# Key weights of the next layer in units of 512 rows and 512 columns, with partial sums added through the identity

## The chip, the cores and the metric

The kernel runs on one core of one Trainium2 chip. The metric is device time of one execution in microseconds; the profiler's span (first to last instruction) is a little shorter. All data are float32.

## What is computed

A two-layer encoder over 256 tokens of width 1024, cut here to its outline and to the part that the change touches:

```python
for i in range(2):
    u = rmsnorm(h, norm_mix_g[i])
    ...                                  # convolution and differential attention, gated, projected
    h = h + merged @ w_out[i]
    m = rmsnorm(mem, norm_mem_g[i])      # mem: 256 rows of 1024
    h = h + cross_attention(rmsnorm(h, norm_x_g[i]), m, w_xq[i], w_xkv[i], w_xo[i])
    h = h + hier_moe(rmsnorm(h, norm_ffn_g[i]), ..., w1[i], w3[i], w2[i])   # 32 experts, 2 per token
return rmsnorm(h, final_norm_g)

def cross_attention(u, m, w_q, w_kv, w_o):
    q = u @ w_q
    kv = m @ w_kv
    k = kv[..., :D]                      # the "cross keys": 256 x 1024
    ...
```

The cross keys of layer 1, `rmsnorm(mem) @ w_xkv[1, :, 0:1024]`, depend on inputs alone. The kernel makes them ahead of time, during the experts of layer 0.

## The kernel before

Each layer is a dense stage (projections, convolution, attention, cross attention, router) and then an expert stage. In the dense stage slabs of 1024 rows by 512 columns come through two landing buffers of `ring`; ACT and DVE split them into a high and a low part and PE multiplies. In the expert stage the 32 experts are worked off in 16 pairs. A pair needs four up slabs of 2 MB (two weight matrices of two experts) and two down slabs of 2 MB. All of these transfers are issued by SP into one queue in the order in which PE wants them; ten slots of SBUF hold the slabs, and SP waits on `freed`, which PE raises as it finishes with slots.

A pair on PE (`pair`, L2373) is: `up_product` (L2309, matmuls at L2325, result in bank 1 of PSUM), the gather of the next pair's tokens (L2287, bank 0), `turn_up` (L2338, transposes at L2343 into bank 2), `down_product` (L2346, matmuls at L2356 into bank 3), `turn_spread` of the next pair (L2298, into bank 2) and `scatter` (L2363, matmuls at L2368 into banks 4 to 7, which hold the sum over experts). ACT reads bank 2 of `turn_spread` with two copies (L1152, L1153) before it signals `scat_ready`; it makes them only when the scatter of the pair before is done. DVE copies the down result from bank 3 (L1727).

The pairs 0 to 2 of a layer are written out, pairs 3 to 14 are a loop over four rounds of three kinds of pair (each kind has its own slots), and pair 15 is `last_pair` (L2416). Between the loop and the last pair PE loads the number of passes (L2440) and branches over a large block that is run only when an expert has more than 32 tokens (L2441).

In layer 0 each round of the loop ends with a key unit, a quarter of the cross keys of layer 1. SP issues its weights (L602) into `key_w`, 1 MB in the buffer of layer 0's residual rows, between the up and the down slabs of the round's third pair. PE multiplies (`key_unit`, L2404, matmuls at L2411) behind that pair's scatter: two groups of 8 matmul calls into the two halves of bank 3. ACT carries the bank to `xkT` (`keys_out`, L1183, one activation of 512 columns at L1186) ahead of its work for the next pair. The next pair's `down_product` waits for `key_out`, because it writes bank 3 too. The moving operand is `memT`, the normed memory, which ACT has scaled by layer 1's gains (`scale_memory`). In the float32 of these products one matmul call is shown as two LDWEIGHTS and two MATMUL.

Of the kernel before, what the change touches and what calls it, by code (L numbers as in the profile page):

```python
# [8 lines left out]
P = 128  # L9
# [4 lines left out]
ACT = mybir.ActivationFunctionType  # L14
# [4 lines left out]
T = 256  # L19
TT = T // P  # L20
D = 1024
DC = D // P
# [8 lines left out]
FF = D // 2  # L31
FC = FF // P
SLAB = 512
# [67 lines left out]
KINDS = len(PAIR_SLOTS)  # L101
TRIPLES = PAIRS // KINDS
# [12 lines left out]
KEY_UNITS = 4  # L115
UNIT = D // KEY_UNITS
# [140 lines left out]
def encoder(nc, consts, x, mem, positions, norm_mix_g, w_in, conv_dw, conv_db, conv_ln_g, conv_ln_b, w_conv_out,  # L257
            lam_q1, lam_k1, lam_q2, lam_k2, subln_g, w_attn_out, w_out, norm_mem_g, norm_x_g, w_xq, w_xkv, w_xo,
            norm_ffn_g, w_group, b_group, w_router, b_router, w1, w3, w2, final_norm_g, out):
    with ExitStack() as ctx:  # L260
# [9 lines left out]
        h_u = sb("h_u", [P, 2, TT * D])  # L270
# [4 lines left out]
        memT = sb("memT", [P, DC, T])  # L275
# [57 lines left out]
        key_w = h_u[:, 0, :].rearrange("p (c n) -> p c n", c=DC)  # L333
# [234 lines left out]
        def _(sp):  # L568
# [30 lines left out]
            def key_unit(i):  # L599

                sp.wait_ge(key_made, i)
                sp.dma_start(key_w, w_xkv[1, :, 0:D].rearrange("(c p) (m n) -> m p c n", p=P, n=UNIT)[i - 1]).then_inc(key_in, 16)  # L602

# [90 lines left out]
            for L in range(LAYERS):  # L694
# [23 lines left out]
                with sp.Fori(1, TRIPLES) as i:  # L718
                    for kind in range(KINDS):
                        pair(L, i * KINDS + kind, kind, unit=i if L == 0 and kind == KINDS - 1 else None)  # L720
# [85 lines left out]
        def _(act):  # L806
# [34 lines left out]
            for L in range(LAYERS):  # L841
# [341 lines left out]
                def keys_out(m):  # L1183

                    act.wait_ge(key_made, m + 2)
                    act.activation(xkT[:, 2 * m:2 * m + 2, :].rearrange("p c t -> p (c t)"), ps[:, 3, :],  # L1186
                                   ACT.Copy).then_inc(key_out, 1)
# [631 lines left out]
        def _(pe):  # L1819
# [33 lines left out]
            units = pe.alloc_register("pe_key_units")  # L1853
            for r in (*rounds, ends, units):
                pe.reg_mov(r, 0)
            for L in range(LAYERS):
# [481 lines left out]
                def turn_up(n):  # L2338

                    pe.wait_ge(up_out, n + 1)  # L2340
                    pe.wait_ge(scat_ready, n + 1)
                    for f in range(FC):
                        last = pe.transpose(ps[:, 2, f * P:(f + 1) * P], up_sb[:, f * P:(f + 1) * P], ident)  # L2343
                    last.then_inc(upt_done, 1)

                def down_product(n, slots, landed, clear=None):  # L2346

                    pe.wait_ge(upt_ready, n + 1)
                    if clear is not None:
                        pe.wait_ge(key_out, clear)  # L2350
# [22 lines left out]
                def pair(slots, ups, downs, more=True, first=False, clear=None):  # L2373
# [13 lines left out]
                    turn_up(n)  # L2387
# [4 lines left out]
                    down_product(n, slots, downs, clear)  # L2392
# [4 lines left out]
                def kind_pair(kind):  # L2397

                    c = pe.snap(rounds[kind])
                    clear = pe.snap(units) + 1 if L == 0 and kind == 0 else None  # L2400
                    pair(PAIR_SLOTS[kind], [(up_in[kind], c * 64 + 64)] * 2, [(down_in[kind], c * 32 + 32)] * 2, clear=clear)
                    pe.reg_add(rounds[kind], rounds[kind], 1)

                def key_unit():  # L2404

                    c = pe.snap(units)
                    pe.wait_ge(key_out, c + 1)
                    pe.wait_ge(key_in, c * 16 + 16)
                    for n in range(2):
                        for k in range(DC):  # L2410
                            last = pe.matmul(ps[:, 3, n * T:(n + 1) * T], key_w[:, k, n * P:(n + 1) * P], memT[:, k, :],  # L2411
                                             start=(k == 0), stop=(k == DC - 1))
                    last.then_inc(key_made, 1)
                    pe.reg_add(units, units, 1)
# [16 lines left out]
                with pe.Fori(1, TRIPLES) as _i:  # L2431
                    for kind in range(KINDS):
                        kind_pair(kind)
                    if L == 0:
                        key_unit()
# [35 lines left out]
```

## Time and profile before

| | |
|---|---|
| median of 3 runs | 1704.52 us (1703.46 to 1704.64) |
| the profiled execution | 1704.51 us |
| its span, first to last instruction | 1702.5 us |
| PE matmul busy | 1475.0 us, 87% |
| DMA, mean over the span | 312 GB/s |
| DMA time in the chain that ended last | 31% |
| mean granted TensorE clock | 0.937 |

Times are microseconds. The profile page cuts the span into 40 equal slices of 42.6 us; the chain of waits is followed back from the last instruction, at each step to what released it. PE is TensorE's matmul side, PEld its weight load, PEldq the sequencer of PE, ACT, DVE, POOL and SP the other engines. "issue" in the chain is time in which the engine waited for nothing that the profile shows. L2411 is line 2411 of the kernel.

### The profile page before, as it was taken

The numbers are of one execution on the slowest core, as the hardware profiler recorded it, in microseconds if no ns is written. First come the engines' busy times: TensorE is split into PE (matmuls) and PEld (weight loads), VectorE is DVE, ScalarE is ACT, GpSimd is POOL, SyncE is SP. The second block draws the span as 40 slices with busy tenths as digits, with TensorE's granted clock in tenths as the row PEclk, the third lists the DMA queues.
The fourth block names the chain that finished last, engine by engine and source line by source line (L and its number), as shares of the span: only waits on it lengthen the run. The fifth ranks groups of instructions, "written<-read, shape, count | busy, mean of one in ns | idle before, by whom it ended". The sixth has DMA issues, their size and how long they took to land.

```text
span 1702.5 us, 23398 instructions
## 1 busy us (share of the span) xinstructions
PE 1475.0 (87%) x9654; PEld 987.3 (58%) x9654; DVE 601.4 (35%) x1012; ACT 515.2 (30%) x825; POOL 52.3 (3%) x102
## 2 busy tenths in 40 slices
PE   8999999999986868778789999999999686767677
PEld 7778889897432423333348798898864232323222
DVE  5556786654110010100045577875531010000101
ACT  5535655553200100000054356655431000000001
POOL 3011000000000000000000110000000000000000
PEclk8999999999998988888899999999999797888889
DMA  8536244766999999999975363347599999999997
GB/s 242 197 124 223 100 149 170 275 245 261 421 427 423 426 429 423 429 424 427 419 297 198 124 209 113 135 163 296 199 371 428 427 427 430 427 430 427 430 426 290
DMA packets 95934, 531.24 MB, mean 312 GB/s; under 512 B 6214, under 2 KB 10502, under 8 KB 68454
## 3 DMA queue, kind: packets, MB, share of 16 engines
q1 hardware_dynamic: 92544, 524.06, 76.6%
q0 software_dynamic: 3296, 5.98, 1.7%
q8 instruction: 59, 0.97, 0.2%
q14 instruction: 23, 0.19, 0.0%
q10 hardware_dynamic: 12, 0.05, 0.0%
HBM read 524.82 MB, written 1.05 MB: 309 GB/s over the span
## 4 chain that ended last, share of the span: by engine, by line
PE 64%; DMA 31%; DVE 3%; ACT 2%; issue 1%; SPq 0%; PEldq 0%; DVEq 0%; ACTq 0%
DMA ring<-in_w_dram 30%; PE ps L2325 16%; PE ps L1891 7%; PE ps L1896 6%; PE ps L1892 6%; PE ps L1947 4%; PE ps L1948 4%; PE ps L1953 4%; PE ps L2368 1%; PE ps L2356 1%; PE ps L2287 1%; PE ps L1916 1%; PE ps L1922 1%; PE ps L1917 1%; PE ps L2053 1%
## 5 line engine op out<-in xcount | busy, mean ns | idle before, releaser
L2325 PE MATMUL ps<-ring,work 128*32 128x512 f32 x1440 | 276.5, 705 | 175.3 <-DMA ring<-in_w_dram 171.9
L1302 DVE TENSOR_TENSOR weight_split<-ring,weight_split 128x1024 fp32r<-128x1024 f32 x216 | 260.5, 1222 | 147.3 <-ACT weight_split L855 145.0
L855 ACT ACTIVATE weight_split<-ring 128x1024 fp32r<-128x1024 f32 x216 | 225.6, 1058 | 199.7 <-PE ps L1953 74.1
L2325 PEld LDWEIGHTS ps<-ring,work 128*32 128x32 f32 x1440 | 68.2, 127 | 367.7 <-DMA ring<-in_w_dram 191.3
L1723 DVE TENSOR_TENSOR work<-tail,ps 128x256 f32<-128x256 f32 x32 | 13.5, 421 | 657.8 <-ACT tail L1171 657.8
L1891 PE MATMUL ps<-operand_split,weight_split 128*128 128x256 f32 x832 | 211.7, 292 | 1.1 <-DVE operand_split L1368 0.5
L1892 PE MATMUL ps<-operand_split,weight_split 128*128 128x256 f32 x832 | 204.4, 283 | 0.0
L2325 PE MATMUL ps<-big,work 128*32 128x512 f32 x576 | 190.6, 694 | 1.0 <-DVE work L1748 1.0
L1891 PEld LDWEIGHTS ps<-operand_split,weight_split 128*128 128x128 f32 x832 | 159.1, 191 | 16.9 <-issue 14.4
L1892 PEld LDWEIGHTS ps<-operand_split,weight_split 128*128 128x128 f32 x832 | 159.4, 192 | 1.1 <-issue 1.0
L1167 ACT ACTIVATE tail<-ps 128x512 f32<-128x512 f32 x32 | 33.8, 1055 | 413.9 <-PE ps L2325 413.9
L2287 PEld LDWEIGHTS ps<-work,big 128*128 128x128 f32 x1024 | 119.4, 192 | 37.7 <-issue 36.6
L2287 PE MATMUL ps<-work,big 128*128 128x64 f32 x1024 | 124.3, 275 | 9.6 <-PE ps L2325 9.6
L2368 PE MATMUL ps<-sqo,tail 128*128 128x512 f32 x256 | 118.4, 605 | 3.4 <-DVE sqo L1727 1.6
L1896 PE MATMUL ps<-operand_split,weight_split 128*128 128x256 f32 x832 | 116.8, 283 | 0.6 <-DVE weight_split L1302 0.6
L1947 PE MATMUL ps<-weight_split,operand_split 128*128 128x512 f32 x288 | 114.1, 396 | 1.7 <-issue 1.7
L1948 PE MATMUL ps<-weight_split,operand_split 128*128 128x512 f32 x288 | 112.9, 392 | 0.0
L1152 ACT ACTIVATE tail<-ps,cst 128x256 f32<-128x256 f32 x32 | 15.1, 473 | 308.6 <-PE ps L2368 282.8
L1896 PEld LDWEIGHTS ps<-operand_split,weight_split 128*128 128x128 f32 x832 | 107.3, 192 | 0.8 <-DVE weight_split L1302 0.8
L2356 PE MATMUL ps<-ring,work 128*32 128x512 f32 x544 | 80.1, 595 | 0.0
L2368 PEld LDWEIGHTS ps<-sqo,tail 128*128 128x128 f32 x256 | 46.0, 189 | 58.2 <-issue 45.9
L1953 PE MATMUL ps<-weight_split,operand_split 128*128 128x512 f32 x288 | 77.4, 391 | 0.0
(271 smaller groups left out, 1732.3 us busy)
## 6 DMA issues: line engine op xcount, KB each, us to landing
ring<-in_w_dram SPq DMA_DIRECT2D x116, 2048.0 KB, 26.8
big<-in_w_dram SPq DMA_DIRECT2D x54, 2048.0 KB, 27.0
ring<-in_w_in_dram SPq DMA_DIRECT2D x28, 2048.0 KB, 8.4
big<-in_w_dram SPq DMA_DIRECT2D x24, 1024.0 KB, 17.7
ring<-in_w_dram SPq DMA_DIRECT2D x16, 1024.0 KB, 17.7
ring<-in_w_xkv_dram SPq DMA_DIRECT2D x6, 2048.0 KB, 8.0
ring<-in_w_attn_out_dram SPq DMA_DIRECT2D x4, 2048.0 KB, 7.7
ring<-in_w_conv_out_dram SPq DMA_DIRECT2D x4, 2048.0 KB, 7.8
```

Of the source, the lines that this page charges most:

```text
L855: act.activation(split_quarter(plan, k, 0), landed_quarter(plan, k), ACT.Copy).then_inc(w_hi, 1)
L1302: dve.tensor_tensor(split_quarter(plan, k, 1), landed_quarter(plan, k), split_quarter(plan, k, 0).bitcast(F32), ALU.subtract).then_inc(w_l ...
L1891: pe.matmul(dst, hi[:, k, :], xs[0][:, k, :], start=(k == 0), stop=False)
L1892: pe.matmul(dst, hi[:, k, :], xs[1][:, k, :], start=False, stop=False)
L1896: last = pe.matmul(dst, lo[:, k, :], xs[0][:, k, :], start=False, stop=(k == DC - 1))
L1947: pe.matmul(dst[s], xh, hi[:, k, :], start=(c == 0 and k == 0), stop=False)
L1948: pe.matmul(dst[s], xl, hi[:, k, :], start=False, stop=False)
L1953: last = pe.matmul(dst[s], xs[0][:, 2 * c + k, s * P:(s + 1) * P], lo[:, k, :], start=False, stop=False)
L2287: last = pe.matmul(ps[:, 0, c * 2 * CAP:(c + 1) * 2 * CAP], uN[:, s, c * P:(c + 1) * P], sel[:, s].rearrange("p e s -> p (e s)"), start=(s ...
L2325: last = pe.matmul(ps[CAP * j:CAP * (j + 1), 1, :], xe[:, k, e * CAP:(e + 1) * CAP], up_slot(slots[j])[:, k, :], start=(k == 0), stop=(k = ...
L2356: last = pe.matmul(ps[CAP * j:CAP * (j + 1), 3, :], up_t[:, f, e, :], down_slot(slots[4 + e])[:, f, half * SLAB:(half + 1) * SLAB], start= ...
L2368: last = pe.matmul(ps[:, 4 + 2 * s + half, :], scat[:, half, s * P:(s + 1) * P], y_sb, start=False, stop=True, skip_group_check=True)
```

## The change

A key unit becomes 512 rows by 512 columns, again 1 MB. Unit i has `half = i // 2` (which 512 of the 1024 output columns) and `part = i % 2` (which 512 of the 1024 rows that are summed over). It makes four groups of 128 output columns, each of 4 matmul calls, into banks 2 and 3 together. A unit of part 0 leaves a partial result, which ACT carries to `xkT`; the unit of part 1 first puts that partial result back into PSUM with a matmul through the identity, one call of 256 columns per group, and adds its own four calls to it. ACT's activation covers both banks, 1024 columns, and writes the same half of `xkT` for both parts.

Because the unit writes bank 2, it waits for `scat_ready` of the next pair, and the next pair's wait for `key_out` moves from `down_product` to `turn_up`. In layer 0 the loop over the rounds is written out on SP and on PE; layer 1 keeps its loops. The counter register of the units goes.

```diff
-        key_w = h_u[:, 0, :].rearrange("p (c n) -> p c n", c=DC)
+        key_w = h_u[:, 0, :].rearrange("p (c n) -> p c n", c=FC)
...
             def key_unit(i):
-                sp.wait_ge(key_made, i)
-                sp.dma_start(key_w, w_xkv[1, :, 0:D].rearrange("(c p) (m n) -> m p c n", p=P, n=UNIT)[i - 1]).then_inc(key_in, 16)
+                half, part = i // 2, i % 2
+                sp.wait_ge(key_made, i + 1)
+                sp.dma_start(key_w, w_xkv[1, part * FF:(part + 1) * FF, half * SLAB:(half + 1) * SLAB].rearrange(
+                    "(c p) n -> p c n", p=P)).then_inc(key_in, 16)
...
-                with sp.Fori(1, TRIPLES) as i:
-                    for kind in range(KINDS):
-                        pair(L, i * KINDS + kind, kind, unit=i if L == 0 and kind == KINDS - 1 else None)
+                if L == 0:
+                    for i in range(1, TRIPLES):
+                        for kind in range(KINDS):
+                            pair(L, i * KINDS + kind, kind, unit=i - 1 if kind == KINDS - 1 else None)
+                else:
+                    with sp.Fori(1, TRIPLES) as i:
+                        for kind in range(KINDS):
+                            pair(L, i * KINDS + kind, kind)
...
                 def keys_out(m):
                     act.wait_ge(key_made, m + 2)
-                    act.activation(xkT[:, 2 * m:2 * m + 2, :].rearrange("p c t -> p (c t)"), ps[:, 3, :],
-                                   ACT.Copy).then_inc(key_out, 1)
+                    half = m // 2
+                    act.activation(xkT[:, 4 * half:4 * half + 4, :].rearrange("p c t -> p (c t)"),
+                                   ps[:, 2:4, :].rearrange("p b n -> p (b n)"), ACT.Copy).then_inc(key_out, 1)
...
-                def turn_up(n):
+                def turn_up(n, clear=None):
+                    if clear is not None:
+                        pe.wait_ge(key_out, clear)
                     pe.wait_ge(up_out, n + 1)
                     pe.wait_ge(scat_ready, n + 1)
...
-                def down_product(n, slots, landed, clear=None):
+                def down_product(n, slots, landed):
                     pe.wait_ge(upt_ready, n + 1)
-                    if clear is not None:
-                        pe.wait_ge(key_out, clear)
...
-                def key_unit():
-                    c = pe.snap(units)
-                    pe.wait_ge(key_out, c + 1)
-                    pe.wait_ge(key_in, c * 16 + 16)
-                    for n in range(2):
-                        for k in range(DC):
-                            last = pe.matmul(ps[:, 3, n * T:(n + 1) * T], key_w[:, k, n * P:(n + 1) * P], memT[:, k, :],
-                                             start=(k == 0), stop=(k == DC - 1))
+                def key_unit(i):
+                    half, part = i // 2, i % 2
+                    pe.wait_ge(key_out, i + 1)
+                    for b in range(2):
+                        if b == 0:
+                            pe.wait_ge(scat_ready, pe.snap(u) + 1)
+                        if b == 0:
+                            pe.wait_ge(key_in, i * 16 + 16)
+                        for n in range(2):
+                            if part:
+                                pe.matmul(ps[:, 2 + b, n * T:(n + 1) * T], ident, xkT[:, 4 * half + 2 * b + n, :], start=True,
+                                          stop=False)
+                            for k in range(FC):
+                                at = (2 * b + n) * P
+                                last = pe.matmul(ps[:, 2 + b, n * T:(n + 1) * T], key_w[:, k, at:at + P],
+                                                 memT[:, part * FC + k, :], start=(k == 0 and part == 0), stop=(k == FC - 1))
                     last.then_inc(key_made, 1)
...
-                with pe.Fori(1, TRIPLES) as _i:
-                    for kind in range(KINDS):
-                        kind_pair(kind)
-                    if L == 0:
-                        key_unit()
+                if L == 0:
+                    for i in range(1, TRIPLES):
+                        for kind in range(KINDS):
+                            kind_pair(kind, i if i > 1 and kind == 0 else None)
+                        key_unit(i - 1)
+                else:
+                    with pe.Fori(1, TRIPLES) as _i:
+                        for kind in range(KINDS):
+                            kind_pair(kind)
```

## Rows read from the trace of the kernel before

**Rows 1.** Page, GB/s moved in 40 equal slices of the span.

```profile
GB/s 242 197 124 223 100 149 170 275 245 261 421 427 423 426 429 423 429 424 427 419 297 198 124 209 113 135 163 296 199 371 428 427 427 430 427 430 427 430 426 290
```

**Rows 2.** Chain that ended last, in order of time: start us, us, what.

```profile
521.58 8.60 PE ps L2325 x64
...
550.96 9.26 PE ps L2325 x64
560.33 22.94 DMA ring<-in_w_dram
583.31 8.45 PE ps L2325 x64
...
642.09 9.78 PE ps L2325 x64
...
674.43 8.81 PE ps L2325 x64
...
824.40 9.07 PE ps L2325 x64
...
846.01 6.91 PE ps L2411 x32
852.91 3.37 issue
856.28 8.49 PE ps L2325 x64
...
867.02 0.43 DVE work L1723
867.57 3.68 PE ps L2356 x32
...
875.72 0.23 PE ps L1947
```

**Rows 3.** Issues by line and their landing: last down half (later of two), then dense slab.

```profile
L597 SPq DMA_DIRECT2D ring<-in_w_dram x1: 2138/2138/2138, 839.6 to 839.6; - x1
...
DMA to landing us min/median/max: 26.6/26.9/27.3
...
L705 SPq DMA_DIRECT2D ring<-in_w_xkv_dram x1: 558/558/558, 843.3 to 843.3; - x1
...
DMA to landing us min/median/max: 29.0/29.0/29.0
```

**Rows 4.** Issues of line L582 (up slabs), 530 to 825 us.

```profile
DMA to landing us min/median/max: 19.7/28.7/39.4
```

**Rows 5.** Timeline, ACT around the last key unit: start us, us, engine line op.

```profile
846.55 0.47 ACT L1153 ACTIVATE tail<-ps,cst 128x256 f32<-128x256 f32 x1
852.95 0.60 ACT L1186 ACTIVATE h_u<-ps 128x512 f32<-128x512 f32 x1 [5.93 <-PE ps L2411]
```

**Rows 6.** Timeline, PE's first up matmul behind three waits; idle before and releaser in brackets.

```profile
583.31 1.06 PE L2325 MATMUL ps<-ring,work 128*32 128x512 f32 x1 [3.65 <-DMA ring<-in_w_dram]
...
674.43 0.75 PE L2325 MATMUL ps<-ring,work 128*32 128x512 f32 x1 [3.13 <-DMA ring<-in_w_dram]
...
1680.18 0.62 PE L2325 MATMUL ps<-ring,work 128*32 128x512 f32 x1 [1.73 <-DMA ring<-in_w_dram]
```

**Rows 7.** Instructions of PE's sequencer by line: duration ns min/median/max, first and last start.

```profile
L2414 PEldq FUSED_REGOPS  x1: 37/37/37, 848.9 to 848.9; - x1
...
L2440 PEldq TENSOR_LOAD <-npass_i x1: 497/497/497, 849.1 to 849.1; - x1
...
L2441 PEldq COMPARE_BRANCH  x2: 5964/5996/6027, 850.0 to 1668.6; - x2
```

**Rows 8.** DMA queues in 492.2 to 583.3, then in 592 to 853: packets, MB, share.

```profile
q8 instruction: 3, 0.05, 0.2%
...
q14 instruction: 3, 0.02, 0.0%
```

**Rows 9.** Stretch by stretch: us, busy time of PE, PEld, DVE, ACT, POOL; granted clock, DMA, GB/s.

```profile
856.30:859.00 2.70, 2.70 (x16) 0.75 (x20) 0.00 (x0) 0.00 (x0) 0.00 (x0) 0.50 1.04 431
```

More of the change, by code:

```diff
@@ L115 @@
 KEY_UNITS = 4
-UNIT = D // KEY_UNITS
 BANKS = 8
@@ L1852, in _ @@
             ends = pe.alloc_register("pe_last_pairs")
-            units = pe.alloc_register("pe_key_units")
-            for r in (*rounds, ends, units):
+            for r in (*rounds, ends):
                 pe.reg_mov(r, 0)
@@ L2386, in pair @@
                         gather(n + 1, 0)
-                    turn_up(n)
+                    turn_up(n, clear)
                     if not more:
@@ L2391, in pair @@
                         gather(n + 1, 1)
-                    down_product(n, slots, downs, clear)
+                    down_product(n, slots, downs)
                     if more:
@@ L2395, in pair, with kind_pair @@
                     scatter(n)
-                def kind_pair(kind):
+                def kind_pair(kind, clear=None):
                     c = pe.snap(rounds[kind])
-                    clear = pe.snap(units) + 1 if L == 0 and kind == 0 else None
                     pair(PAIR_SLOTS[kind], [(up_in[kind], c * 64 + 64)] * 2, [(down_in[kind], c * 32 + 32)] * 2, clear=clear)
                     pe.reg_add(rounds[kind], rounds[kind], 1)
-                def key_unit():
-                    c = pe.snap(units)
-                    pe.wait_ge(key_out, c + 1)
-                    pe.wait_ge(key_in, c * 16 + 16)
-                    for n in range(2):
-                        for k in range(DC):
-                            last = pe.matmul(ps[:, 3, n * T:(n + 1) * T], key_w[:, k, n * P:(n + 1) * P], memT[:, k, :],
-                                             start=(k == 0), stop=(k == DC - 1))
+                def key_unit(i):
[14 more added lines that the diff above has]
+                                                 memT[:, part * FC + k, :], start=(k == 0 and part == 0), stop=(k == FC - 1))
                     last.then_inc(key_made, 1)
-                    pe.reg_add(units, units, 1)
                 def last_pair():
```

## The prediction

> **What bounds the kernel now.** The slices of the page come first [rows 1]: the two expert stages (slices 11 to 20 and 31 to 39) hold the transfer rate at 419 to 430 GB/s with no dip, against 100 to 300 for most of the rest: weights stream without a pause. The change touches the first of these stages alone, so I read the chain of waits there next, in order of time [rows 2]. Up to 824.40 every pair of experts begins where a DMA piece of the chain ends, that is when its last up weights land (560.33 + 22.94 is 583.3), and 64 matmuls of L2325 follow. A pair without a key unit lasts 29.38 us (521.58 to 550.96); one that has a unit's weights in the queue lasts 32.35 (550.96 to 583.31) and 32.34 us (642.09 to 674.43). There are four units, the last of them behind the pair that begins at 824.40. From there on the chain holds no DMA piece at all: it runs through PE's own work of that pair, through the key unit's 6.91 us, 3.37 us of "issue", the last pair's products, and the next layer's first products at 875.72. So the stage has two regimes: before 824.40 bytes in the queue count and PE's work does not; after it PE's work counts and bytes do not. Each part of the change is worth something in one regime only.
>
> **The DMA part.** A unit stays 1 MB and four units stay 4 MB, but its runs of memory are 2 KB (512 columns) instead of 1 KB. Today's price of a unit is the difference of the pairs above, 32.35 less 29.38, 2.97 us. A price for 2 KB runs stands just behind the stage: the next layer's first dense slab, 2 MB in rows of 512 columns, is queued behind the last down half. That half lands at 839.6 + 27.3 = 866.9 and the slab at 843.3 + 29.0 = 872.3 [rows 3], 5.4 us for 2 MB, 2.7 us for 1 MB. I take 2.97 less 2.7, 0.27 us saved per unit. Bounds: nothing, and the rate of the experts' own long runs, 12 MB in 29.38 us or 2.45 us per MB, which would save 0.52. The Trainium skill (DMA: Bandwidth & Descriptors, section "Why small descriptors are slow (HBM only)") gives each packet about 3 extra cycles beside one per 32 bytes; by that estimate 67 cycles for 2 KB replace 70 for two of 1 KB, 0.13 us per unit, and the sum below would be 0.4 us higher. The row shows more than that, and I go by the row.
>
> Three units are ahead of 824.40, so 3 x 0.27 = 0.8 us (0 to 1.56) arrives there. The fourth unit's share lands in the PE-bound tail: its cover is that the last down half lands at 866.9 while its product starts at 867.57 and wants that half about 1.8 us later.
>
> Could a later PE drain the queue? SP issues an up slab 19.7 us or more before it lands [rows 4]. A PE that is 3 us late leaves the queue full.
>
> **The PE part, per unit.** Three things are added.
>
> First, the unit now writes bank 2 besides bank 3, so it waits for `scat_ready`: ACT must have read bank 2 for the next pair. Today the unit's matmuls follow the last scatter matmul without a gap, at 846.01; ACT's two copies (L1152, L1153) only begin when that scatter is done and end at 846.55 + 0.47 = 847.02 [rows 5]. With about 0.1 us for the release (867.02 + 0.43 to 867.57 in the chain) PE starts 1.1 us later (1.0 to 1.3, the upper end if the first load of weights, which now lies under a matmul, adds as much as a matmul). Behind this wait on PE stands the unit alone; behind the unit stands the next pair.
>
> Second, units 1 and 3 (part 1) start each of four groups with a matmul through the identity. A unit of 16 calls shows 32 matmuls in 6.91 us, so a call is two of 0.216 us; four more calls are 8 x 0.216 = 1.73 us.
>
> Third, ACT's eviction L1186 grows from 512 to 1024 columns, from 0.60 us [rows 5] to 1.2 at most. Its reader, the next `turn_up`, comes behind a whole up product, 8.49 us in the last pair: nothing. For the same reason the wait that moves from `down_product` to `turn_up` costs nothing. If that cover were gone, 0.6 us.
>
> Unit 0 adds 1.1 us in front of a PE that waits 3.65 us for weights [rows 6]: nothing, and unit 2 is its like. Unit 1 adds 1.1 + 1.73 = 2.83 us where PE waits 3.13 us, of which the faster transfer takes 0.27: it just fits, and the next pair begins 29 us later with a DMA wait again. Unit 3 has no such cover. Its 3.37 us of idle look like the others' but are "issue": the sequencer, having handed out the last matmul, leaves the loop (0.2 us from L2414 to L2440), loads the pass count and takes the branch of L2441, 6.03 us [rows 7]; the last pair's first weights are reached at 856.28 because of that. Whatever delays the last key matmul delays the start of this sequence by as much. The whole 2.83 us goes on the path, less the 0.2 us of the loop's end, which falls away when the loop is written out.
>
> **The loops written out.** PE and SP now run 12 pairs as straight code instead of a loop run four times. The pair with a unit lasted 32.35 us in that round and 32.34 in a later one: nothing, with 12 x 16 KB at 428 GB/s = 0.5 us as the other bound. The chain shows no stall in that first round either: its pairs begin where their transfers land.
>
> **The clock.** After the 3.37 us of idle the granted clock is 0.50 from 856.3 to 859.0 [rows 9], so 2.7 us at 1.2 GHz cost 1.35 us. The idle stretch moves by 2.6 us but keeps its length, so I leave the cost as it is; bounds are that it vanishes (-1.35) or doubles (+1.35). The new idle of 1.1 us ahead of the unit should keep 2.4 GHz: after an idle of 1.73 us the matmuls of L2325 took 0.62 us, after one of 3.65 us 1.06 [rows 6].
>
> **The sum.** -0.8 (transfers) + 1.1 (wait) + 1.73 (identity) - 0.2 (loop's end) = +1.83 us. The profiled execution took 1704.51 us with a span of 1702.5, and the median of the runs shown is 1704.52, so no correction between them: 1704.5 + 1.8 = 1706.3 us, 0.11% more. A difference under 0.2% (3.4 us) can't be told from no change here, so the forecast is "no change", on the slower side.
>
> **Rivals.**
>
> (a) Slower: straight code stalls PE at a page of instructions. A fetch that is not ahead costs what the branch shows, up to 6.0 us; one of them after 824.40 gives 1704.5 + 1.8 + 6.0 = 1712.3 us (+0.46%). It decides as soon as it exceeds 1.5 us there; an earlier one shows only where it exceeds the wait for weights. Against it: straight pairs and the loop's first round show no such gap. Chance 8%.
>
> (b) Slower: half clock strikes the key unit. If 1.1 us of idle do bring 0.50, the 40 matmuls of unit 3 begin slow; with a slow stretch as long as the 2.7 us seen, +1.35 us, and with the upper bounds of wait and transfer 1704.5 + 1.83 + 1.35 + 0.2 + 0.8 = 1708.7 us. Against it: the 1.73 us row. Chance 7%.
>
> (c) Faster than forecast: the far branch gets cheap. Straight code may already have fetched what lies beyond the skipped body, so the 6.03 us and with them the 3.37 us of idle and the 1.35 us of slow clock vanish: 1704.5 + 1.83 - 3.37 - 1.35 = 1701.6 us. The Trainium skill (Runtime: NRT & Kernel Launch, section "Instruction fetch mechanics") says that a taken branch to a target outside the fetched window waits for a transfer, and that fetching runs ahead in sequence only; by that rule the distance to the target, which the change leaves alone, keeps the stall. The trace agrees as far as it goes: 5.96 us at the same branch in the next layer [rows 7]. Chance 6%.
>
> (d) Faster than forecast: the last unit's delay is absorbed, for instance because the next layer's opening has slack that the chain hides, and transfers gain their whole bound: 1704.5 - 1.56 - 0.2 = 1702.7 us. Against it: PE's products follow each other from 875.72 with no gap in the chain. Chance 7%.
>
> **How the numbers follow.** The forecast has 72%. Its own bounds: lowest terms 1.0 + 1.73 - 0.2 - 1.56 - 1.35 = -0.4 us, highest 1.3 + 1.73 - 0.2 + 0 + 0.5 + 1.35 = +4.7 us, hence 1704.1 to 1709.2. They take in (b), and leave out (a), (c) and (d), 21%; reaching down to 1702.6 takes in (d) and leaves 14% outside. Range 1702.6 to 1709.2. Slower by over 0.2% (above 1707.9 us): (a), most of (b), and the forecast's top, 16%. Faster by over 0.2% (below 1701.1): only (c) together with large transfer gains, 4%. The rest, 80%, is within.
>
> **What would show it.** In the profile after: pairs with a unit last about 32.1 us, not 32.35; PE idles about 1.1 us between the last scatter matmul and the unit's first one, released by ACT; units 1 and 3 have 40 matmuls in 8.6 us; the distance from the fifteenth pair's start (824.40 today) to the last pair's start is 34.5 us, not 31.9; the branch still takes about 6 us. I am wrong if that distance stays at 32, if issue gaps show up in PE's straight code, or if the next layer wins the delay back.

## The result, and the profile after

The changed kernel takes 1706.46 us (median of 18 runs, 1704.63 to 1708.28) against 1704.07 us for the kernel before (18 runs, 1700.49 to 1705.87): ratio 1.0015, 95% interval [1.0009, 1.0021], 2.4 us more (1.5 to 3.6 by the interval). The forecast was 1706.3 us, no change that can be told, on the slower side. With 18 runs of each kernel the interval leaves out 1, so a difference of this size can be told after all. The profiled execution took 1707.72 us with a span of 1705.8.

The slices of the page still show two expert stages that stream without a dip, and there are a few more packets in the instruction queue, q8 (before: 59 packets). Page of the kernel after, GB/s in 40 slices and one line of the queues (packets, MB, share):

```profile
GB/s 241 197 124 222 101 147 181 263 247 270 427 426 426 427 424 429 427 425 427 420 270 197 123 196 128 121 176 286 208 360 427 427 428 429 428 428 428 428 427 294
...
q8 instruction: 71, 1.16, 0.3%
```

The chain in order of time answers to [rows 2]; a pair starts where a line of 64 up matmuls (now L2331) starts. L2374 is the scatter, L1158 and L1159 ACT's two copies, L2420 the matmuls through the identity, L2424 the unit's own. Chain of the kernel after: start us, us, what.

```profile
549.09 9.00 PE ps L2331 x64
...
581.15 7.12 PE ps L2331 x64
...
610.88 8.82 PE ps L2331 x64
...
641.42 8.91 PE ps L2331 x64
...
673.49 7.12 PE ps L2331 x64
...
764.27 7.12 PE ps L2331 x64
...
793.99 9.43 PE ps L2331 x64
...
824.55 9.51 PE ps L2331 x64
...
842.92 3.68 PE ps L2374 x8
...
847.23 0.38 ACT tail L1159
847.65 0.70 PE ps L2420 x2
848.35 1.73 PE ps L2424 x8
...
856.55 3.07 issue
859.62 8.81 PE ps L2331 x64
...
879.38 0.23 PE ps L1953
```

Four things are to be read from the starts.

- Pairs with a unit last 32.06 (549.09 to 581.15) and 32.07 us (641.42 to 673.49); the third, from 732.23 to 764.27, 32.04. Before they took 32.35, 32.34 and 32.28.
- Pairs without a unit, in the same places before 29.37, 29.41, 29.37 and 29.48 us, now last 29.73, 30.54 (581.15 to 610.88 to 641.42), 29.72 and 30.56 (764.27 to 793.99 to 824.55). That is 120.55 less 117.63, 2.9 us, and the forecast has no such term.
- From the fifteenth pair's start to the last one's it is 35.07 us, before 31.88: 3.19 more.
- The next layer begins at 879.38, 3.66 us later than at 875.72 [rows 2].

From the fourth pair's start to the last one's this sums to 369.28 us against 364.07: 5.21 = 3.19 + 2.92 - 0.80 (three units) - 0.10 (the two pairs between). The span grew by 3.3 us only. Of the 1.9 us between, 1.34 are the first three pairs, ahead of the loop: they took 67.27 us where those of the kernel before took 68.61, which is another thing that the forecast lacks.

Around the last unit, the rows that answer to [rows 5, 6] (timeline of the kernel after: start us, us, engine line op, idle before and releaser in brackets):

```profile
847.13 0.47 ACT L1159 ACTIVATE tail<-ps,cst 128x256 f32<-128x256 f32 x1
...
847.65 0.70 PE L2420 MATMUL ps<-h_u,cst 128*128 128x256 f32 x2 [1.06 <-ACT tail L1159]
...
856.59 1.02 ACT L1193 ACTIVATE h_u<-ps 128x1024 f32<-128x1024 f32 x1 [8.99 <-PE ps L2424]
...
859.62 0.61 PE L2331 MATMUL ps<-ring,work 128*32 128x512 f32 x1 [3.07 <-issue]
```

PE waits 1.06 us for ACT's second copy; the unit then runs from 847.65 to 856.55, 8.90 us instead of 6.91. The eviction takes 1.02 us instead of 0.60, in the shadow of the branch. The branch answers to [rows 7] and the clock to [rows 9]. Source view of the branch (duration ns min/median/max, starts), then stretches (us, busy PE, PEld, DVE, ACT, POOL, granted clock, DMA, GB/s), both of the kernel after:

```profile
L2457 PEldq COMPARE_BRANCH  x2: 5956/5962/5968, 853.4 to 1670.8; - x2
```

```profile
581.15:610.88 29.73, 18.95 (x142) 8.59 (x142) 2.49 (x6) 2.27 (x4) 0.00 (x0) 0.89 1.01 428
610.88:641.42 30.54, 20.64 (x142) 8.76 (x142) 2.50 (x6) 2.28 (x4) 0.00 (x0) 0.84 1.00 422
673.49:702.85 29.36, 18.94 (x142) 8.59 (x142) 2.49 (x6) 2.68 (x5) 0.00 (x0) 0.89 1.00 427
859.62:862.20 2.58, 2.58 (x16) 0.77 (x20) 0.00 (x0) 0.00 (x0) 0.00 (x0) 0.60 0.99 409
```

DMA queues of the kernel after, from 592 to 853 us, the second stretch of [rows 8], where no packet of q8 came before (packets, MB, share):

```profile
q8 instruction: 10, 0.16, 0.3%
q14 instruction: 3, 0.02, 0.0%
```

The branch still costs 5.96 us. Ten packets of q8 came in this stretch, 12 more in the whole execution, as many as the prediction counted. The two long pairs move 428 and 422 GB/s, the short one 427. A pair's six slabs of 2 MB would take 29.8 us at 422 GB/s, so a slower stream makes at most 0.4 us of the step from 29.37 to 30.54 us.

### The profile page after: what moved, and what is told of

Read it like the earlier page. It is cut to its first block, busy times and chain, and to the rows that moved or that the text cites. A ratio compares the mean times of both kernels' runs of the same rounds, so it can differ in the third digit from the quotient of the medians.

```text
span 1705.8 us, 23304 instructions
## 1 busy us (share of the span) xinstructions
PE 1478.0 (87%) x9670; PEld 989.3 (58%) x9670; DVE 601.3 (35%) x1012; ACT 517.1 (30%) x825; POOL 52.5 (3%) x102
## 4 chain that ended last, share of the span: by engine, by line
PE 63%; DMA 31%; DVE 3%; ACT 2%; issue 1%; SPq 0%; PEldq 0%; DVEq 0%; ACTq 0%
DMA ring<-in_w_dram 30%; PE ps L2331 16%; PE ps L1897 7%; PE ps L1902 6%; PE ps L1898 6%; PE ps L1953 4%; PE ps L1954 4%; PE ps L1959 4%; PE ps L2374 1%; PE ps L2293 1%; PE ps L2362 1%; PE ps L1928 1%; PE ps L1922 1%; PE ps L1923 1%; PE ps L2059 1%
## 5 line engine op out<-in xcount | busy, mean ns | idle before, releaser
L2331 PE MATMUL ps<-ring,work 128*32 128x512 f32 x1440 | 275.8, 707 | 172.2 <-DMA ring<-in_w_dram 169.1
L2331 PEld LDWEIGHTS ps<-ring,work 128*32 128x32 f32 x1440 | 68.2, 127 | 363.9 <-DMA ring<-in_w_dram 188.6
L1730 DVE TENSOR_TENSOR work<-tail,ps 128x256 f32<-128x256 f32 x32 | 13.5, 421 | 663.0 <-ACT tail L1177 663.0
L2331 PE MATMUL ps<-big,work 128*32 128x512 f32 x576 | 187.9, 682 | 1.0 <-DVE work L1755 1.0
L2374 PE MATMUL ps<-sqo,tail 128*128 128x512 f32 x256 | 118.4, 605 | 3.3 <-DVE sqo L1734 1.6
L1158 ACT ACTIVATE tail<-ps,cst 128x256 f32<-128x256 f32 x32 | 15.2, 474 | 308.5 <-PE ps L2374 282.8
L2374 PEld LDWEIGHTS ps<-sqo,tail 128*128 128x128 f32 x256 | 46.0, 189 | 58.1 <-issue 45.9
```

The source lines that it names most:

```text
L2331: last = pe.matmul(ps[CAP * j:CAP * (j + 1), 1, :], xe[:, k, e * CAP:(e + 1) * CAP], up_slot(slots[j])[:, k, :], start=(k == 0), stop=(k = ...
L2374: last = pe.matmul(ps[:, 4 + 2 * s + half, :], scat[:, half, s * P:(s + 1) * P], y_sb, start=False, stop=True, skip_group_check=True)
```

## The experiments

Two questions stood open: does the tail cost what its steps say, and what makes the pairs without a unit long? My theory for the second was soon the instruction packets of PE's straight code, the edit that the prediction had costed at nothing; the rival was that the long pairs are chance, a matter of how the queue happens to run. Each ratio is to the kernel before on the same chip, with its 95% interval.

**Loops of layer 0 written out, nothing else** (kernel before, on SP and PE):

```diff
-                with pe.Fori(1, TRIPLES) as _i:
-                    for kind in range(KINDS):
-                        kind_pair(kind)
-                    if L == 0:
+                if L == 0:
+                    for _i in range(1, TRIPLES):
+                        for kind in range(KINDS):
+                            kind_pair(kind)
                         key_unit()
+                else:
+                    with pe.Fori(1, TRIPLES) as _i:
+                        ...
```

> The kernel before with the loops of layer 0's experts written out on SP and PE and nothing else changed. Theory P (the some 12 more instruction packets share the transfer engines, and hold back whichever share of the weights they meet; it costs time when that share is the last to land): 1.5 to 3 us slower less 0.2 us for the loop's end, 1705.4 to 1706.9 us, and two or three pairs without a unit that last over 29.6 us. Theory Q (the packets cost nothing, as the prediction took them): 1703.9 us, all such pairs 29.3 to 29.5 us, the way from the fifteenth to the last pair 31.7 us.

Measured: 1705.21 against 1703.24 us, ratio 1.0011 [1.0002, 1.002], 70 packets of q8. Its chain (up products at L2330):

```profile
581.71 9.77 PE ps L2330 x64
...
612.62 9.68 PE ps L2330 x64
...
642.09 8.60 PE ps L2330 x64
```

The first of these pairs lasts 30.91 us, and its like in the fourth round 30.87, where the kernel before has 29.4: 3.0 us in these pairs of the trace and 2.0 by the medians, from an edit that moves no work at all.

**PE's loop written out in both layers, SP's loops kept** (kernel before):

```diff
-                with pe.Fori(1, TRIPLES) as _i:
+                for _i in range(1, TRIPLES):
                     for kind in range(KINDS):
```

> The kernel before with PE's loop written out in both layers, SP's loops kept: this doubles the added instruction packets. P: 3 to 6 us slower than before, 1707 to 1710 us, and pairs over 29.6 us in layer 1's experts too, where before none is over 29.4. Q: 1703.7 us and no longer pairs.

Measured: 1707.97 against 1703.24 us, ratio 1.0027 [1.0017, 1.0037], 81 packets. Layer 0 has two long pairs again (612.11 to 643.17 in the chain is 31.06, the other 30.99); layer 1 gets long ones, where the loop of the kernel before has 29.36 to 29.39 throughout. Chain in layer 1 of this kernel:

```profile
1564.65 9.03 PE ps L2325 x64
...
1594.72 9.35 PE ps L2325 x64
...
1624.47 9.83 PE ps L2325 x64
```

The pairs from 1564.65 and 1594.72 last 30.07 and 29.75 us; in these rounds no kernel that keeps layer 1's loop has one over 29.41. So it is PE's straight code, not SP's. A pair of 29.72 us from 1387.70, in the first round, shows less: some kernels with the loop have a long pair there too (below). 59, 70 and 81 packets go with 0, +2.0 and +4.7 us; neither interval holds 1. Of the further 2.7 us, layer 1's later rounds show 1.4 in the trace.

**The changed kernel without the identity matmuls** (the partial sums are left out of the result):

```diff
-                            if part:
-                                pe.matmul(ps[:, 2 + b, n * T:(n + 1) * T], ident, xkT[:, ...], start=True, stop=False)
...
-                                start=(k == 0 and part == 0), stop=(k == FC - 1))
+                                start=(k == 0), stop=(k == FC - 1))
```

> The changed kernel without the matmuls through the identity; the units of part 1 start afresh, so the partial sums of part 0 are left out of layer 1's cross keys. If the last unit's matmuls are all on the path: 1.7 us less than the changed kernel, 1704.7 us, and 33.3 us from the fifteenth to the last pair instead of 35.07. If the next layer's opening or the last pair's transfers absorb the delay: no change from 1706.5 us.

Measured: 1704.72 against 1703.24 us, ratio 1.0012 [1.0003, 1.002]. Chain:

```profile
823.87 9.53 PE ps L2331 x64
...
846.99 7.17 PE ps L2421 x32
854.17 3.19 issue
857.36 7.11 PE ps L2331 x64
```

Fifteenth to last pair is 33.49 us, 1.58 less than 35.07. Eight matmuls cost what 8 x 0.216 says, within 0.15 us. What is left above 31.88, 1.61 us, is, to 0.01 us, the wait (1.06), the unit's slower start behind it (7.17 us instead of 6.91) and the 0.46 us that this pair's own up product took more than before (9.53 against 9.07), less 0.18 of "issue". The times alone, a ratio of 1.0012 beside the changed kernel's 1.0015, don't tell the two apart; the trace does.

**The changed kernel with the unit in banks 0 and 3** instead of 2 and 3, so that it needn't wait for ACT's copies; it waits for the gather's bank 0 (`xe_ready`), the wait for `key_out` goes ahead of the gather, and ACT evicts with two activations of 512 columns:

```diff
-                            pe.wait_ge(scat_ready, pe.snap(u) + 1)
+                            pe.wait_ge(xe_ready, pe.snap(u) + 1)
...
-                                last = pe.matmul(ps[:, 2 + b, n * T:(n + 1) * T], key_w[:, k, at:at + P],
+                                last = pe.matmul(ps[:, 3 * b, n * T:(n + 1) * T], key_w[:, k, at:at + P],
```

> The changed kernel with the unit in banks 0 and 3 instead of 2 and 3, so that it need not wait for ACT's reading of bank 2; ACT carries the two banks with two activations, and the next pair waits for key_out behind its up product. If the wait is on the path in the last unit: the idle 1.06 us before the unit go and the way from the fifteenth to the last pair falls from 35.07 to about 33.8 us, 1705.2 us in all. If the wait is covered: 1706.5 us.

Measured: 1705.17 against 1703.24 us, ratio 1.0012 [1.0004, 1.0021]. Fifteenth to last pair is 33.78 us (823.45 to 857.24), 1.29 less than in the changed kernel; the scatter's 3.70 us from 841.67 run into the unit without the idle stretch of 1.06. The first two matmuls take 0.43 us here, 0.70 behind the wait. The wait is as long as the idle time said, and it can be had back by the choice of a bank. Here too the ratio alone, 1.0012 beside 1.0015, would not show it.

**The transfers alone** (kernel before; 512 x 512 weights land, the products take them for 1024 x 256, so the keys come from other weights):

```diff
-                sp.dma_start(key_w, w_xkv[1, :, 0:D].rearrange("(c p) (m n) -> m p c n", p=P, n=UNIT)[i - 1]).then_inc(key_in, 16)
+                sp.dma_start(key_w.rearrange("p c n -> p (c n)").rearrange("p (c n) -> p c n", c=FC),
+                             w_xkv[1, 0:FF, :].rearrange("(c p) (m n) -> m p c n", p=P, n=SLAB)[i - 1]).then_inc(key_in, 16)
```

> The kernel before, loops kept, with the unit's transfer alone changed to 512 rows of 512 columns (2 KB runs) into the same buffer; PE multiplies as before, so layer 1's cross keys come from the wrong weights. Pairs with a unit fall from 32.3 to about 32.05 us, the other pairs stay at 29.4 because no instruction packets are added; three units count: 0.9 us less than before. Theory Q, by which the long pairs of the changed kernel come with the new transfers: pairs of 29.7 to 30.6 us show up here too and it is 1 to 2 us slower.

Measured: 1702.7 against 1704.6 us, ratio 0.9991 [0.9982, 1.0]. Pairs with a unit last 32.08, 31.98 and 32.08 us (one of them 640.71 to 672.69 in the chain below), layer 0's others 29.36 to 29.47 with the loop kept. This part of the change is worth 0.8 us in the pairs; the rest of the 1.9 us by the medians is inside the interval, which just reaches 1.

```profile
640.71 9.01 PE ps L2326 x64
...
672.69 10.09 PE ps L2326 x64
```

**PE's loop put back under the new units.** Two kernels, both from the changed one. The first has the loop of the kernel before and four units like unit 0, without identity; the second a loop of two rounds, run twice, with the identity.

```diff
+                with pe.Fori(1, TRIPLES) as _i:
+                    for kind in range(KINDS):
+                        kind_pair(kind, L == 0 and kind == 0)
+                    if L == 0:
+                        key_unit(0)
```

> The straight kernel without the identity matmuls (e2_no_identity) with one thing put back: PE's loop over the rounds in layer 0. All four units are made like unit 0 (no partial sum, always the first 512 rows and columns), so the keys of layer 1 are not the right ones. SP's loop stays written out. If the instruction packets of PE's straight code are the loss: 59 packets instead of 70 or 71, all pairs without a unit 29.4 to 29.5 us (none at 29.7 to 31), fourth to last pair 3.0 us shorter than in e2_no_identity (367.6), about 364.6, and a median about 2 to 3 us under the 1.5 us that e2 stood above the kernel before: ratio 0.9990 to 1.0002. If the long pairs are a chance of the queue that has nothing to do with the packets: pairs of 30 to 31 us stay and the ratio stays at 1.0009 to 1.0012.

Measured: 1704.12 against 1703.84 us, ratio 1.0004 [0.9995, 1.0013], 59 packets. Chain:

```profile
582.13 7.12 PE ps L2332 x64
...
611.49 9.99 PE ps L2332 x64
...
640.89 8.95 PE ps L2332 x64
```

These pairs last 29.36 and 29.40 us, their like in the fourth round 29.37 and 29.38; in the straight kernel without identity they were 30.40, 29.80, 30.40 and 29.80, 2.9 us more in all. From the fourth pair's start to the last one's it is 363.87 us against 367.62; 0.73 of these 3.75 us lie behind the fifteenth pair's start. The medians follow with less: 0.0008 between the ratios, 1.4 us where 2 to 3 were expected, and the intervals overlap. The trace decides this, the times alone would not.

Layer 1 of the same kernel, whose loop is kept in all kernels but one, shows the effect without any straight code. In the loop's first round its chain has one pair of 30.92 us, with a packet of q8 at 1398.2:

```profile
1383.97 9.46 PE ps L2332 x64
...
1414.89 9.36 PE ps L2332 x64
```

Three other kernels have one of 29.68 to 30.33 us there, the rest none over 29.43. So a loop's first round, which fetches its body, can cost as much as a straight round.

The second kernel, with the loop of two rounds:

```diff
+                if L == 0:
+                    with pe.Fori(0, TRIPLES // 2) as _i:
+                        for part in range(2):
+                            for kind in range(KINDS):
+                                kind_pair(kind, kind == 0)
+                            key_unit(part)
```

> The changed kernel with PE's loop of layer 0 kept, but two rounds long and run twice, so that a body holds a unit of part 0 and one of part 1, identity matmuls included. The half that the partial sum is read from is always the first, which makes the second half of the keys wrong. If the packets are the loss: about six fewer of them than the changed kernel's 71 (65), long pairs in the first two rounds alone (1.5 us lost in pairs 6 to 8, none in pairs 12 to 14), a median about 1.5 us under the changed kernel's, ratio 1.0003 to 1.0009. If a body twice as long no longer stays in PE's instruction memory: 71 packets, long pairs in all rounds, ratio 1.0015. Rival (packets without effect): long pairs without respect to the packets, ratio 1.0015.

Measured: 1710.55 against 1703.84 us, ratio 1.004 [1.0027, 1.0054], 73 packets instead of the 65 expected: the second of the theories named there. A body of two rounds is not kept; it comes again. The page and the chain, just behind the second round's unit:

```profile
q8 instruction: 73, 1.20, 0.3%
```

```profile
671.87 2.81 issue
674.68 8.81 PE ps L2332 x64
...
700.94 9.79 PE ps L2332 x64
```

Here PE starts the pair out of 2.81 us of "issue" and not out of a DMA wait: the jump back takes longer than the wait for weights. The next pair is 26.26 us and makes it good, so the stretch from the fourth to the last pair, 369.02 us, is no longer than the changed kernel's 369.28. The 4 us by which its median lies above the changed kernel's are not in that stretch, and I leave them open. In this profile 2.1 us more than in the changed kernel's lie between layer 0's last pair and layer 1's first (404.54 against 402.41 us), where the other kernels range from 400.7 to 405.1.

**The units two pairs earlier in each round.** If the last unit's cost comes from being last, a unit behind the first pair of each round should cost PE nothing. From the kernel before (loops kept, old units):

```diff
-                        pair(L, i * KINDS + kind, kind, unit=i if L == 0 and kind == KINDS - 1 else None)
+                        pair(L, i * KINDS + kind, kind, unit=i if L == 0 and kind == 0 else None)
...
-                        if n >= 2 * KINDS and n % KINDS == 0:
-                            keys_out(n // KINDS - 2)
+                        if n > KINDS and n % KINDS == 1:
+                            keys_out(n // KINDS - 1)
...
-                    clear = pe.snap(units) + 1 if L == 0 and kind == 0 else None
+                    clear = pe.snap(units) + 1 if L == 0 and kind == 1 else None
...
-                    if L == 0:
-                        key_unit()
+                        if L == 0 and kind == 0:
+                            key_unit()
```

> The kernel before, loops and units kept, with each unit behind the first pair of its round instead of the third, so that the last one lies behind the thirteenth pair, under a wait for weights. If PE's work behind the fifteenth pair sets the end of the stage: the unit's 6.9 us leave that stretch, the branch starts earlier, and the last pair starts some 6.7 us earlier behind the fifteenth (25 us instead of 31.9), of which the landing of its second up halves gives back about half: 3 to 4 us faster than before. If the last weights' landing sets it: no change.

Measured: 1701.41 against 1704.6 us, ratio 0.9985 [0.9976, 0.9995]. Chain:

```profile
826.04 9.63 PE ps L2325 x64
...
838.26 28.28 DMA ring<-in_w_dram
866.59 1.97 PE ps L2356 x16
```

The last pair now waits for bytes: a DMA piece ends at 866.54, the second half of the last down product follows. Idle time in front of the last pair's up products is still there, 3.71 us, but lies beside the transfer. So of the 6.91 us that left this stretch some 3 come back in the median, as expected.

The same move in the changed kernel (new units, straight code; SP and ACT are moved by the same edits as above):

```diff
-                            kind_pair(kind, i if i > 1 and kind == 0 else None)
-                        key_unit(i - 1)
+                            kind_pair(kind, i + 1 if kind == 1 else None)
+                            if kind == 0:
+                                key_unit(i - 1)
```

> The changed kernel with each unit behind the first pair of its round. The wait and the identity matmuls of the last unit leave the path with the rest of it: 1.06 + 1.73 us and the unit's own 6.9 us; what stays of the change are the faster transfers (-0.9 us) and the instruction packets (+2 to +3 us). Against the early units of the old shape: 1 to 2 us slower; against the changed kernel: 5 to 6 us faster.

Measured: 1702.36 against 1704.6 us, ratio 0.9984 [0.9975, 0.9993]; by the medians 0.95 us behind the kernel above, beside 1 to 2 expected, and by the intervals its equal. Against the changed kernel the ratios differ by 0.0031, 5.3 us, as expected. Its chain ends in the same way:

```profile
828.55 9.40 PE ps L2331 x64
840.78 27.36 DMA ring<-in_w_dram
868.19 1.97 PE ps L2362 x16
```

Both beat both kernels. Where the last pair waits for bytes, the identity and the wait are hidden and only the packets remain as a cost.

**Both kernels profiled once more**, to see which stretches repeat:

> The kernel before, profiled a second time. Is the in-stage difference larger than that of the medians because one profile of before happened to lose time ahead of the loop? The way from the fourth pair's start to the last pair's is 364.1 us in the first profile and should repeat within 0.5 us, with no pair without a unit over 29.6 us. The way from the first to the fourth pair (68.6 us) may differ by 1 to 1.5 us if a packet holds back other shares this time.

> The changed kernel, profiled a second time. P: again two stretches of two pairs each that lose about 1.5 us, 3 us in all, so that the fourth to the last pair's start takes 368.5 to 369.5 us. Q (the long pairs were chance): 366 to 367 us, all pairs without a unit 29.3 to 29.5 us.

Single runs of 1704.72 (before) and 1704.81 us (after), beside 1703.34 for the kernel before on that chip. From the fourth pair's start to the last one's: 364.23 us (364.07 in the first profile) and 368.61 (369.28). Long pairs of the kernel after:

```profile
579.35 7.12 PE ps L2331 x64
...
609.47 9.57 PE ps L2331 x64
...
639.60 9.86 PE ps L2331 x64
```

30.12 and 30.13 us here instead of 29.73 and 30.54, and 30.13 and 30.04 in the fourth round: the sum, 2.8 us above the kernel before, stays near 3, its split varies. From the fifteenth pair's start to the last one's it is 31.81 (before) and 34.53 us (after). The first three pairs took 69.37 (before) and 67.29 us (after): that difference repeats too, though the other kernels lie between 67.05 and 68.43 us, with the loop kept or not. Other stretches don't repeat: from layer 0's last pair to layer 1's first it is 402.04 and 404.35 us in the two profiles of the kernel before, and its last pair's 64 up matmuls took 8.49 us the first time and 9.93 the second (after: 8.81 and 8.60). So one pair of profiles says +3.3 us of span, the other +0.1, and the medians of 18 runs +2.4.

## Why a packet of 16 KB costs more than its bytes

The trace shows 16 semaphore events for each weight transfer; I take each for the landing of one share of it. The landing of every share in the kernel after, worked out from these events (last landing us, SP's line, then the shares' distance from their median in us, the last four of 16):

```
586.01 L591 ...  0.86  0.93  1.04  1.18
591.25 L591 ...  0.65  0.77  0.91  1.26
...
610.84 L581 ...  0.68  0.80  0.90  1.28
616.89 L591 ...  0.68  0.82  1.28  2.44
621.80 L591 ...  0.68  0.81  1.28  2.45
```

Slabs land 4.90 us apart. Twice it is more: 5.24 us at 591.25, behind a packet of q8 at 585.0, and 6.05 at 616.89, behind one at 614.2. At 616.89 one share went from 0.90 to 2.44 us, a setback of some 1.5 us where the record of a packet is 1.0 to 1.1 us long, and so it stays from slab to slab (2.45 at 621.80). PE waits for the last share: its pair starts at 610.88, 0.04 us behind the last landing. So a packet costs landing time only if it hits a share that is, or becomes, the last: packets at 632.5 and 663.0 moved other shares and landings stayed 4.89 to 4.90 us apart. In the kernel before, from 573 to 637 us, no packet came and the 16 distances agree from slab to slab within 0.05 us. In layer 1 of the kernel without identity, with PE's loop, the packet at 1398.2 moved the last share from 0.90 to 2.59 us, and that slab landed 6.58 us behind the one before it.

The kernel before pays some of this price too, but earlier: its last share was 2.28 us behind the median by 578, the changed kernel's 1.18 at 576. The 1.1 us between them are the most of the 1.34 us by which its first three pairs were longer. The thirteen profiles bear this out: where the last share was 1.1 to 1.4 us behind the median at the fourth pair's start, the first three pairs had taken 67.05 to 67.33 us (five profiles), at 1.6 to 1.8 us 67.60 to 68.28 (three), at 2.4 to 2.5 us 68.14 to 68.61 (four), at 2.97 us 69.37.

So the 3.0 us are not the packets' whole account. From the first pair's start to the fifteenth's, the two profiles of the kernel before take 400.80 and 401.80 us, its two forms with PE's loop written out 402.79 and 403.53. With the new transfers it is 399.68 and 399.42 us with the loop, 401.27 to 401.62 in the five profiles with straight code or the loop of two rounds (the kernels with early units have a unit more in this stretch and are left out). Both groups say about 1.9 us, the size of the medians' 2.0 and 1.4: the rest of the 3.0 is lag that the kernels with the loop had taken on earlier.

This section is worked out from the records; that packets are the cause of the long pairs is shown by the kernels with PE's loop written out, in both layers, and by the one with it put back. That it is a share which falls behind was not tested by an edit of its own, and why the packets ahead of the loop cost less in most straight kernels is not known.

## Why the prediction was right

The total, 1706.3 against 1706.46 us, is right and the terms of the last unit and of the transfers are confirmed. But one term was mis-sized, and differences that the forecast doesn't have made up for it: that the total fits to 0.2 us is luck.

- **Transfers, -0.8 us** (0.27 each): right. 0.29, 0.27 and 0.24 us in the three pairs, and about as much with the transfers alone (0.27, 0.36 and 0.20). The Trainium skill's rule (DMA: Bandwidth & Descriptors, section "Why small descriptors are slow (HBM only)"), from which 0.13 us was worked out as an estimate, gives half of what was measured; the row behind the stage was the better guide. The last slab and down half land where they did (872.3 and 866.9 us, as [rows 3]), so the fourth unit gains nothing.
- **Wait for `scat_ready`, +1.1 us in the last unit**: right, 1.06, released by L1159; with banks 0 and 3 it goes and 1.29 us come back.
- **Identity, +1.73 us**: right, though the unit grew by 1.99 (8.90 against 6.91): its first two matmuls took 0.70 us behind the wait, and 0.43 in the kernel with banks 0 and 3, where no wait stands before them. The upper end of the wait's bounds had named that, as the first load of weights. Without the identity 1.58 us come back.
- **Loop's end, -0.2 us**: 3.07 instead of 3.37 us of issue, 0.3.
- **The tail as a whole**: 34.5 us forecast, 35.07 measured. 1.06 + 1.99 - 0.30 = 2.75 of the 3.19 are the terms above; 0.44 is the fifteenth pair's own up product, 9.51 against 9.07, which is not of the change: in the second profiles it took 8.80 and 8.78 us and the tail was 34.53.
- **Units 0 to 2 at no cost**: right. Unit 1, which "just fits", left PE 0.66 us of waiting.
- **The eviction and the wait for `key_out` at no cost**: right, 1.02 us under 3.07 of issue.
- **The loops written out, "nothing", at most 0.5 us**: this is the term that failed. 12 packets cost 3.0 us in the stretch from the fourth to the last pair, six times the bound, and about 1.9 us over the stage up to the fifteenth pair, four times the bound. The bound took the packets' bytes at the queue's mean rate; but PE waits for the last of 16 shares, and a packet sets back one share by more than its mean part (0.90 to 2.44 us). The loop's first round, from which the prediction took its "nothing", holds three packets; they came where the last share wasn't touched. One round was too small a sample: in four other profiles the first round of layer 1 has a pair of 29.68 to 30.92 us. By the Trainium skill (Runtime: NRT & Kernel Launch, section "Instruction fetch mechanics") crossing a 16 KiB boundary is mostly hidden. On PE itself the trace agrees: no gap in the straight code was seen. Beside a full weight queue it does not, by the 3.0 us above.
- **What covered it**: in the trace 1.3 us less ahead of the loop (2.1 in the second profiles). The sum of the first profiles is then still 0.9 us above what the medians show, and that of the second 2.3 below; the stretch between the layers and the last pair's clock alone vary by more than 2 us. The forecast had none of these.
- **The clock, bounds of 1.35 us**: the last pair's 64 up matmuls took 8.49 us before and 8.81 after, +0.3; in the second profiles 9.93 and 8.60, -1.33. Across all kernels it was more than the bounds (below).
- **Rivals.** (a) No page stall on PE. (b) The unit ran at full clock behind its 1.06 us: a pitch of 0.216 us to a matmul, as before. (c) The branch still took 5.96 us. (d) Nothing was won back behind the last pair's start: the next layer began 19.76 us after it, 19.44 before, and the 0.3 between them are the up matmuls.

## What to carry to other kernels

Where weights stream without a pause and PE waits for each transfer's last share, code that is fetched anew is not free: keep loops whose body stays in PE's instruction memory, and count instruction packets beside the weight queue before writing a loop out. Work that is free in the middle of such a stage costs time in the last round, where the next thing is PE's own: the 2.8 us added to unit 1 hid under a wait for weights, those added to unit 3 did not. Moved two pairs earlier, the units gave both kernels some 3 and 5 us (ratios 0.9985 and 0.9984), until the last weights' landing took over; by the medians that is more than the cheaper transfer gives (0.9991), though those intervals overlap. Where a bound for a small cost is worked out from mean rates, ask who waits for the slowest part.

## What the runs showed that was not expected

- A body of one round is kept in PE's instruction memory and one of two is not: written out, four rounds bring 12 packets more (71 against 59), about 3 to a round, where the kept loop brings none after its first round [rows 8]; a loop of two rounds run twice brought 73 in place of 65.
- After some 3.1 to 3.7 us of idle PE, the same 64 up matmuls of the last pair took from 7.11 us to 10.09. The granted clock shows it: 1.00 from the start in the kernel without identity behind 3.19 us of idle, 0.60 in the first 2.6 us of the changed one behind 3.07, 0.50 in the first 2.7 us before behind 3.37 [rows 9], that is 2.4 GHz, a mixture, and 1.2 GHz. Where the matmuls took 10 us the half clock lasted longer: 0.50 in the next 2.7 us as well, 0.98 in the kernel before. The length of the idle time alone doesn't decide it: 3.23 us in the changed kernel's second profile went with 0.50, 3.24 in the kernel with banks 0 and 3 with 1.00. The kernel before alone had 8.49 and 9.93 us in its two profiles, so that pair spreads the time by up to 3 us, whatever the change. What decides is open. Stretch views of the kernel without identity and, behind it, of the one with only the loops written out:

```profile
857.36:860.10 2.74, 2.74 (x28) 0.96 (x32) 0.00 (x0) 0.00 (x0) 0.00 (x0) 1.00 1.03 428
...
860.24:862.94 2.70, 2.70 (x20) 0.67 (x16) 0.00 (x0) 0.00 (x0) 0.00 (x0) 0.50 1.02 419
```
